# The even layer's output projection by seven block products in place of eight, for the tiles from the third on

## The chip, the cores and the metric

One core of one Trainium2 chip runs the kernel. The metric is the device time of one execution in microseconds (us). It was taken in three runs of the kernel before; lower is better.

## The reference

The reference is a trunk of two layers on 1024 tokens of width 1024, all in fp32. Layer 0 ("even") has three kinds of attention (latent, sliding window, memory), layer 1 ("odd") two. Each layer ends in the same way:

```python
y = concatenate([o_mla, o_swa, o_mem], axis=-1) @ w_out   # even: [1024, 1536] @ [1536, 1024]
x = x + rms_norm(y, norm_post[l])
# and the next layer begins with
h = rms_norm(x, norm_pre[l + 1])
```

Only the first of these lines, in layer 0, is computed in another way by the change: `y = o @ w_out` with 1536 terms for each of 1024 x 1024 outputs.

## The kernel before, in words

Work goes in blocks (stages) with a barrier between them. In each stage every engine has a program of its own, written out by hand in the order in which it runs, and engines wait for each other on counting semaphores. There is no planner in the stages of interest here. Tokens are cut into eight tiles of 128 (`QB` = 8). `oT` holds the attention output transposed, as 12 slices of 128 features by 1024 tokens (1536 features in all; a half is `H` = 6 slices). `wo(k)` is slice k of `w_out`, 128 rows by 1024 columns. `hT` holds the normalized input of a layer, transposed, eight slices of 128 features by 1024 tokens.

The even layer ends in `output_stage` (line 1095), called with 12 slices, and with `tail=first_halves`. For tile t:

- TensorE (line 1147) multiplies: 12 slices by two halves of 512 columns, 24 matmuls of 128x512, into the two PSUM banks 0 and 1 or 2 and 3, in turn. It waits until the tile two before has been read. Then it transposes the normalized row of tile t - 1 (line 1136), eight 128x128 pieces, into banks 4 to 7.
- ScalarE squares the row and sums it (1175), takes a root (1177), does the same for the new x (1181, 1183), and copies half of the transposed row into `hT` (1168).
- VectorE turns the sum into a mean (1192, 1194), scales the row by root and gain (1209), adds the skip input (1212, `res_done`), scales by the second root into `xn_w` (1220, `xn_done`), and copies the other half of the transposed row into `hT` (1198).
- SyncE loads the rest of the weights (1092), the gain, four weight slots of the next layer, and per tile the skip input (1119); it stores each tile (1122, 1124).
- GpSimd has nothing to do.

Every instruction in an engine's program waits behind those before it. TensorE ends with `tail(pe, 0)`: eight 128x512 products of the next layer's first weights with tiles 0 to 3 of `hT` (line 2075); then the transposes of tile 7; then `tail(pe, 1)`, eight more.

The odd layer ends in `output_by_sevens` (line 1226), with eight slices (half: four) and without a following norm. It takes tiles 0 and 1 as `output_stage` does (1269), and tiles 2 to 7 in three pairs. A pair is a 2 x 2 matrix of blocks (two tiles by two halves of the features) times a 2 x 2 matrix (two halves of the features by two halves of the columns), and is computed with seven block products in place of eight (Strassen in Winograd's form; line 1277), of sums of blocks: `S1` to `S4` on the left, `T1` to `T4` on the right. VectorE makes the left sums and `T1`, `T2` (1342 to 1357), GpSimd `T3` and `T4` (1333, 1336). The products go through six banks; ScalarE copies the first (1315), and VectorE adds the others (1389) into the rows `y_a`, `y_b` in SBUF. ScalarE squares them (1318, 1322, 1325), VectorE makes the mean (1371, 1406, 1410), scales (1375) and adds the skip input (1362).

Of the kernel before, what the change touches and what calls it, by code (L numbers as in the profile page):

```python
# [32 lines left out]
ALU = mybir.AluOpType  # L33
ACT = mybir.ActivationFunctionType
AX = mybir.AxisListType

P = 128
SEQ = 1024
D = 1024
MEM = 256  # L40
KT = D // P
QB = SEQ // P
HALF = 512
# [5 lines left out]
EPS = 1e-6  # L49
# [24 lines left out]
OUT_LAG = 2  # L74
LAG = 2
LOOK = 2


def make_constants():
# [24 lines left out]
def trunk(nc, a):  # L104
    ctx = ExitStack()

    def sb(name, width, dt=F32):
        return ctx.enter_context(nc.sbuf_tensor(name, [P, width], dt))
# [3 lines left out]
    def sem(name):  # L112
        layer_sems.append(nc.alloc_semaphore(name))
        return layer_sems[-1]
# [6 lines left out]
    ident = consts[:, C_ID:C_ID + P]  # L121
# [5 lines left out]
    hT = hT_t[:, :].rearrange("p (k t) -> p k t", k=KT)  # L127
    oT_t = sb("oT", 12 * SEQ)
    oT = oT_t[:, :].rearrange("p (k t) -> p k t", k=12)
    wsl_t = sb("w_slots", 4 * KT * P)  # L130
    wsl = wsl_t[:, :].rearrange("p (s k n) -> p s k n", s=4, k=KT)
    gains = sb("gains", 64)
    band = sb("band", HEADS * 256)
    small = sb("small", 256)
# [5 lines left out]
    def lasting(name, width, dt=F32):  # L140
        held = ExitStack()
        return held.enter_context(nc.sbuf_tensor(name, [P, width], dt)), held
    work, work_held = lasting("work", 24500)
    PS = ctx.enter_context(nc.psum_tensor("PS", [P, 8, HALF], F32))

    def carve(*widths):
        at, out = 0, []
        for w in widths:
            out.append(work[:, at:at + w])
            at += w  # L150
        assert at <= 24500, at
        return out

    x1_dram = nc.dram_tensor("x1_scratch", (SEQ, D), F32, kind="Internal").ap()
# [177 lines left out]
    def weight_queue(tag, jobs, kept=()):  # L332


        w_in = [kept_sem(f"{tag}w_in{s}") for s in range(4)]
        used = [n for n, job in enumerate(jobs) if job[0]]

        def send(sp, m):
            for dst, src in jobs[used[m]][0](wsl[:, m % 4]):
                sp.dma_start(dst, src).then_inc(w_in[m % 4], 16)  # L340
        return dict(w_in=w_in, used=used, send=send, first=lambda sp: [send(sp, m) for m in range(4)])
# [743 lines left out]
    def output_queue(tag, w_out, tiles, row_runs, wo, n_first):  # L1085

        wo_in = [sem(f"{tag}wo{k}") for k in range(tiles)]

        def send(sp, ks):
            for k in ks:  # L1090
                for r0, r, n in row_runs(k):
                    sp.dma_start(wo(k)[r0:r0 + n, :], w_out[r:r + n, :]).then_inc(wo_in[k], 16)
        return dict(wo_in=wo_in, send=send, first=lambda sp: send(sp, range(n_first)), rest=lambda sp: send(sp, range(n_first, tiles)))

    def output_stage(tag, w_out, tiles, row_runs, post_gain, x_src, out_dst, next_gain, wo, queue, also_load=None, tail=None):
# [13 lines left out]
        with nc.Block() as block:  # L1109
# [80 lines left out]
            def _(dve):  # L1190
# [5 lines left out]
                def copy(t):  # L1196
                    dve.wait_ge(tr_done, t + 1)
                    nc.vector.tensor_tensor(hT[:, 4:8, t * P:(t + 1) * P], PS[:, 5 + 2 * (t % 2), :].rearrange("p (k n) -> p k n", k=4),
                                            next_gain[:, 4:8].unsqueeze(2).to_broadcast([P, 4, P]), ALU.mult).then_inc(hev_dve, 1)
# [23 lines left out]
                if fused:  # L1223
                    copy(QB - 1)

    def output_by_sevens(tag, post_gain, x_src, out_dst, row_runs, wo, queue, left_sums, right_sums):


        xt_w, y_w, g_w, sq_w = carve(2 * D, 4 * D, D, D)
        xt, yt = xt_w.rearrange("p (s n) -> p s n", s=2), y_w.rearrange("p (s n) -> p s n", s=4)  # L1230
        stat, stat2 = small[:, 40:40 + QB], small[:, 50:50 + QB]
        H = KT // 2
        lo, hi = slice(0, HALF), slice(HALF, D)
        wo_in = queue["wo_in"]
        x_in, out_done = [sem(f"{tag}x{p}") for p in range(2)], [sem(f"{tag}out{p}") for p in range(4)]
        g_in, left_done, right_done, far_done = (sem(tag + n) for n in ("g", "left", "right", "far"))
        y_done, product, copied, summed, sq_done, part_sq, var_done, rt_done, scaled, res_done = (
            sem(tag + n) for n in ("y", "seven", "copied", "summed", "sq", "partsq", "var", "rt", "scaled", "res"))
        row = lambda t: PS[:, 2 * t:2 * t + 2, :].rearrange("p b n -> p (b n)")
        bank = lambda n: (4, 5, 6, 7, 0, 1)[n % 6]  # L1240
        emptied = lambda n: (summed, 6 * (n // 7) + n % 7) if n % 7 else (copied, n // 7 + 1)
        left = lambda t, half: oT[:, half * H:(half + 1) * H, t * P:(t + 1) * P]
        S1, S2, S3, S4 = ([left_sums[:, (4 * p + n) * HALF:(4 * p + n + 1) * HALF].rearrange("p (k n) -> p k n", k=H) for p in range(3)] for n in range(4))
        T1, T2, T3, T4 = (w.rearrange("p (k n) -> p k n", k=H) for w in right_sums)
# [250 lines left out]
    at = 7 * SEQ  # L1495
# [179 lines left out]
    queue = weight_queue("p0", even_jobs)  # L1675
# [131 lines left out]
    even_wo_w = work[:, 9 * SEQ:21 * SEQ]  # L1807
    even_wo = lambda k: even_wo_w[:, k * SEQ:(k + 1) * SEQ]
    assert 15 * SEQ <= even_top
    even_out = output_queue("o0", a["w_out_even"], 12, even_rows, even_wo, 6)  # L1810
    mla_plan = unit_plan([mla_track], 3, MLA_PT)
    mla_jobs = [mla_q(hf, 0, 0) for hf in range(2)] + [mla_k(0, 0), mla_v(0, 0)]
# [38 lines left out]
    for h in range(2 * PAIRS):  # L1851
        i, c = divmod(h, 2)
        swa_jobs += [query_times(swa_plan, 1, h, query_job("q_m", wsl[:, 3], q_mem, P, i, c), 2),
                     gate_times(swa_plan, 1, h, gate_job("gate_m", swa_gate_m, 8, i, c, swa_tmp))]
        if 2 <= h + 1 < 2 * PAIRS:
            i, c = divmod(h + 1, 2)
# [15 lines left out]
    work = sb("work_odd", 24500 - 8 * SEQ - 2 * 64)  # L1872
# [18 lines left out]
    at = 2 * SEQ  # L1891
# [204 lines left out]
    jobs = (odd_jobs + [first_query_job] + hidden_jobs + memory_jobs[:2] + [(None, hidden_turned, turned_out)]  # L2096
            + memory_jobs[2:4] + [(None, compressed, compressed_out)] + memory_jobs[4:])
    queue = weight_queue("p1", jobs)
    output_stage("o0", a["w_out_even"], 12, even_rows, a["norm_post"][0], a["x"], x1_dram, gains[:, 32:40], even_wo, even_out, queue["first"], tail=first_halves)
    nc.clear_and_free_semaphores(layer_sems)  # L2100
    nc.all_engine_barrier()
    layer_sems.clear()
# [103 lines left out]
    for h in range(2 * PAIRS):  # L2206
        i, c = divmod(h, 2)
# [7 lines left out]
    def nsa_late(sp, bias_done, fill_done, done_n):  # L2215
# [8 lines left out]
                    lead=3, free_banks=lambda s, job: [7], late_load=nsa_late, stagings=nsa_stagings, general_dve=nsa_general,  # L2224
                    setup_pool=nsa_clear, stage_us=4.0)
    output_by_sevens("o1", a["norm_post"][1], x1_dram, a["out"], odd_rows, odd_wo, odd_out, hT_t[:, 0:6 * SEQ],
                     (oT_t[:, 8 * SEQ:10 * SEQ], oT_t[:, 10 * SEQ:12 * SEQ], hT_t[:, 6 * SEQ:8 * SEQ], work[:, 13 * D:15 * D]))
    ctx.close()
# [6 lines left out]
def build(nc, arrays):  # L2235
    a = {}
    for name, v in arrays.items():
        ap = nc.dram_tensor(name, v.shape, mybir.dt.from_np(v.dtype), kind="ExternalInput").ap()
        a[name] = ap[0] if name in SQUEEZE else ap
    a["out"] = nc.dram_tensor("out", (1, SEQ, D), F32, kind="ExternalOutput").ap()[0]  # L2240
    trunk(nc, a)
# [11 lines left out]
```

## Time and profile before

| | |
|---|---|
| median of 3 runs | 1634.01 us (1631.46 to 1635.05) |
| the profiled execution's own time | 1630.37 us |
| its span (first to last instruction) | 1628.6 us |
| TensorE busy | 1577.5 us, 97% |
| VectorE, ScalarE, GpSimd busy | 578.6, 585.5, 522.7 us |
| the even layer's output projection | 714.0 to 899.7 us |
| the odd layer's output projection | 1518.6 us to the end |

The rows give a start and a duration in us, the engine (PE is TensorE's matmuls, PEld its weight loads, DVE VectorE, ACT ScalarE, POOL GpSimd, SPq the DMAs that SyncE issues), the line of the code, and what is written and read with shapes; x24 counts instructions that a row merges. An fp32 matmul has two records. The end of a matmul is modelled, so the distance of starts is what a matmul costs.

### The profile page before, as it was taken

To read this page: it belongs to the slowest core of one execution; us is meant where nothing else is said; L and a number is where in the kernel's file an instruction comes from. 1 tells how busy PE (TensorE), PEld (TensorE's weight loads), DVE (VectorE), ACT (ScalarE), POOL (GpSimd) and SP (SyncE) were. 2 spreads that over 40 slices of the span, in tenths; PEclk is the share of its full clock that TensorE was granted. 3 is DMA by queue.
4 is the path that set the end of the run, shared out by engine and by line. 5 is a ranking of instruction groups with operands and counts; after the bars stand their busy time and mean duration, and the time that the engine had idled before them with its cause. 6 is when DMAs were issued, how large, how long until landed. Compare 5 with 4: busy or idle time off the path is not lost. (4 is left out here: it accounts for less than half of the span.)

```text
span 1628.6 us, 21441 instructions
## 1 busy us (share of the span) xinstructions
PE 1577.5 (97%) x7512; PEld 948.4 (58%) x7512; DVE 578.6 (36%) x1742; ACT 585.5 (36%) x1570; POOL 522.7 (32%) x498
## 2 busy tenths in 40 slices
PE   6999999999999999999999999999999999999997
PEld 5665556555555555544444487667667667667443
DVE  3453645443122222212222301134444344444634
ACT  4132445443333333311112112245546445455211
POOL 0012435344332322320000200255656556556400
PEclk9999999999999999999999999999999999999999
DMA  8512110000501010042110821210010010100322
GB/s 241 140 65 39 23 24 4 21 1 1 130 13 40 14 40 14 1 137 83 52 52 26 215 63 55 63 27 14 1 40 14 1 38 17 27 14 1 130 78 78
DMA packets 110436, 82.98 MB, mean 51 GB/s; under 512 B 51392, under 2 KB 99648, under 8 KB 109920
## 3 DMA queue, kind: packets, MB, share of 16 engines
q1 hardware_dynamic: 107776, 71.82, 16.1%
q0 software_dynamic: 2384, 9.08, 2.0%
q8 instruction: 62, 1.02, 0.3%
q14 instruction: 70, 0.57, 0.1%
q10 hardware_dynamic: 144, 0.49, 0.1%
HBM read 68.27 MB, written 11.01 MB: 49 GB/s over the span
## 5 line engine op out<-in xcount | busy, mean ns | idle before, releaser
L763 PE MATMUL PS<-hT,w_slots 128*128 128x512 f32 x864 | 409.5, 595 | 4.8 <-DVE queries L1977 1.8
L998 POOL TENSOR_SCALAR work_odd<-work_odd 128x64 f32<-128x64 f32 (+8 forms) x224 | 260.1, 1174 | 202.3 <-DVE work_odd L1066 169.8
L998 POOL TENSOR_SCALAR work<-work 128x256 f32<-128x256 f32 (+7 forms) x160 | 196.0, 1226 | 339.9 <-DVE work L1063 339.7
L763 PEld LDWEIGHTS PS<-hT,w_slots 128*128 128x128 f32 x864 | 148.9, 191 | 110.1 <-issue 108.7
L1045 DVE CUSTOM_DVE_ANT_0 PS<-PS,work_odd 128x64 f32<-128x64 f32 (+4 forms) x192 | 105.3, 558 | 188.5 <-PE PS L903 178.9
L959 ACT ACTIVATE work<-PS 128x256 f32<-128x256 f32 (+3 forms) x192 | 80.4, 432 | 252.8 <-PE PS L931 252.4
L1147 PE MATMUL PS<-work,oT 128*128 128x512 f32 x384 | 166.0, 592 | 0.7 <-PEq L830 0.7
L959 ACT ACTIVATE work_odd<-PS 128x384 f32<-128x384 f32 (+3 forms) x228 | 99.5, 461 | 177.7 <-PE PS L931 176.7
L903 PE MATMUL PS<-keys,queries 128*128 128x512 f32 (+4 forms) x512 | 139.5, 395 | 0.0
L968 ACT ACTIVATE work_odd<-PS,work_odd 128x64 f32<-128x64 f32 (+8 forms) x224 | 123.5, 556 | 29.7 <-DVE work_odd L1045 27.9
L1147 PEld LDWEIGHTS PS<-work,oT 128*128 128x128 f32 x384 | 72.4, 190 | 89.3 <-issue 89.3
L903 PEld LDWEIGHTS PS<-keys,queries 128*128 128x128 f32 x512 | 84.4, 191 | 51.2 <-issue 39.0
L968 ACT ACTIVATE work<-PS,work 128x257 f32<-128x257 f32 (+9 forms) x160 | 91.7, 573 | 38.0 <-DVE work L1054 25.7
L931 PE MATMUL PS<-consts,work_odd 128*128 128x128 f32 x624 | 98.4, 279 | 1.4 <-POOL work_odd L998 1.2
L165 PE MATMUL PS<-hT,w_slots 128*128 128x512 f32 x224 | 96.9, 593 | 0.7 <-PEq L203 0.7
L1054 DVE TENSOR_REDUCE work<-PS 128x1 f32<-128x256 f32 (+7 forms) x96 | 62.1, 646 | 67.5 <-PE PS L903 62.6
L931 PEld LDWEIGHTS PS<-consts,work_odd 128*128 128x128 f32 x624 | 70.9, 141 | 22.6 <-issue 14.6
L931 PE MATMUL PS<-consts,work 128*128 128x128 f32 x472 | 82.1, 282 | 1.8 <-POOL work L998 0.9
L920 PE MATMUL PS<-work_odd 128*64 128x128 f32 x1184 | 78.8, 278 | 5.0 <-ACT work_odd L959 5.0
L903 PE MATMUL PS<-work 128*128 128x256 f32 (+5 forms) x224 | 74.1, 425 | 3.3 <-issue 1.8
L920 PEld LDWEIGHTS PS<-work_odd 128*64 128x64 f32 x1184 | 63.3, 137 | 19.5 <-issue 8.5
L165 PEld LDWEIGHTS PS<-hT,w_slots 128*128 128x128 f32 x224 | 42.4, 190 | 53.0 <-issue 53.0
(274 smaller groups left out, 1959.5 us busy)
## 6 DMA issues: line engine op xcount, KB each, us to landing
w_slots<-w_mem_kv SPq DMA_DIRECT2D x16, 512.0 KB, 4.1
w_slots<-w_in_odd SPq DMA_DIRECT2D x13, 512.0 KB, 4.0
work<-x SPq DMA_DIRECT2D x8, 512.0 KB, 8.9
w_slots<-w_in_even SPq DMA_DIRECT2D x8, 512.0 KB, 4.2
w_slots<-w_in_even SPq DMA_DIRECT2D x16, 256.0 KB, 3.9
work<-w_out_even SPq DMA_DIRECT2D x8, 512.0 KB, 6.2
work_odd<-x SPq DMA_DIRECT2D x8, 512.0 KB, 4.5
x_scratch<-work_odd SPq DMA_DIRECT2D x8, 512.0 KB, 2.9
```

The lines of the kernel that those rows point to most:

```text
L165: ins = nc.tensor.matmul(PS[:, b + c, :], w[:, k, :], hT[:, k, c * HALF:(c + 1) * HALF], start=k == 0, stop=k == KT - 1)
L763: return nc.tensor.matmul(PS[:, bank, :], w[:, m, :], hT[:, m, cut], start=m == 0, stop=m == KT - 1)
L903: ins = nc.tensor.matmul(PS[:, u["bank"] + b, o:o + w], q, u["tr"]["k_ap"](u, p, c, w), start=n == 0, stop=n == len(qs) - 1)
L920: ins = nc.tensor.matmul(o, tr["v_ap"](b, hf, kind, t), pt_sb[:, cell * P:(cell + 1) * P], start=b["first"] and hf not in seen, stop=b["la ...
L931: ins = nc.tensor.transpose(PS[:, TP[grp["g"] % 2], x * P:(x + 1) * P], p_sb[:, col:col + P], ident)
L959: nc.scalar.activation(pt_sb[:, grp["cell"] * P:grp["cell"] * P + w], PS[:, TP[grp["g"] % 2], 0:w], ACT.Copy).then_inc(ev_done, 1)
L968: ins = nc.scalar.activation(p_sb[:, p["p"]:p["p"] + w], part_logits(u, p), ACT.Exp, scale=-1.0, bias=negmax[:, p["col"]:p["col"] + 1], ac ...
L998: ins = nc.gpsimd.tensor_scalar(cut, cut, coef[:, p["col"]:p["col"] + 1], None, ALU.mult)
L1045: ins = nc.vector.tensor_tensor_reduce(out=lg, in0=lg, in1=u["tr"]["bias"](p), scale=1.0, scalar=3e38, op0=ALU.add, op1=ALU.min, accum_out=mn)
L1054: ins = nc.vector.tensor_reduce(out=mn, in_=lg, op=ALU.min, axis=AX.X)
L1147: ins = nc.tensor.matmul(PS[:, 2 * (t % 2) + c, :], oT[:, k, t * P:(t + 1) * P], wo(k)[:, c * HALF:(c + 1) * HALF], start=k == 0, stop=k = ...
```

## The change

`output_stage` is replaced, for the even layer, by a new function with the same program for tiles 0 and 1 and block products for tiles 2 to 7. It has 12 slices, so a block product has six matmuls. Between the products it transposes the rows that are ready: tile b - 2 after the second product of the pair (a, b), tile a after the seventh. At the end one half of the tail comes ahead of the last transposes, the other behind them; which half comes first is exchanged.

The sums of blocks need room. The right ones (18 pieces of 128x512) lie in ten free pieces of the work buffer, which grows by 520 columns, in four 2 x 256 pieces of `hT` at tiles 6 and 7 (not yet written then) and in four 2 x 256 pieces of `oT` at tiles 0 and 1 (read by then). `T3` goes in place, over the right half of `wo(0)` to `wo(5)`, and the left sum `S3` over the first half of tile b in `oT`. The other left sums lie in `hT` at tiles 4 and 5 for the first two pairs, in `oT` at tiles 2 and 3 for the third. There are four banks for products, since the other four hold transposes. Left sums of the next pair are made by VectorE during the present pair; GpSimd makes the in-place `T3` and then `T4`, after tile 1's products.

```diff
-    output_stage("o0", a["w_out_even"], 12, ..., even_wo, even_out, queue["first"], tail=first_halves)
+    right_slots = [free_w[:, n * HALF:(n + 1) * HALF] for free_w in even_free for n in range(free_w.shape[1] // HALF)]
+    right_slots += [hT[:, 2 * n:2 * n + 2, 6 * P:8 * P] for n in range(4)]
+    right_slots += [oT[:, 2 * n:2 * n + 2, 0:2 * P] for n in range(4)]
+    even_output_by_sevens("o0", 12, even_rows, ..., even_wo, even_out,
+                          (right_slots[0:6], right_slots[6:12], right_slots[12:18]), (even_left_1, even_left_1, even_left_3), queue["first"], first_halves)

+        bank = lambda n: n % 4
+        emptied = lambda n: (summed, 6 * (n // 7) + n % 7) if n % 7 else (copied, n // 7 + 1)
+        T1, T2, T4 = right
+        def row_sum(n, p):                       # on VectorE
+            a, b = 2 * p, 2 * p + 1
+            s1, s2, s4 = left_sums[p - 1]
+            if n == 0:
+                ins = nc.vector.tensor_tensor(s1, left(b, 0), left(b, 1), ALU.add)
+            elif n == 1:
+                ins = nc.vector.tensor_tensor(s2, s1, left(a, 0), ALU.subtract)
+            elif n == 2:
+                ins = nc.vector.tensor_tensor(left(b, 0), left(a, 0), left(b, 0), ALU.subtract)
+            else:
+                for j in range(H):
+                    ins = nc.vector.tensor_tensor(s4[j], left(a, 1)[:, j, :], s2[:, j, :], ALU.subtract)
+            return ins.then_inc(left_done, 1)

+            # TensorE, after tiles 0 and 1 and transposes(0)
+                def block_product(n, a_of, b_of):
+                    if n >= 4:
+                        pe.wait_ge(*emptied(n - 4))
+                    for j in range(H):
+                        moving = b_of(j)
+                        ins = nc.tensor.matmul(like(PS[:, bank(n), :], moving), a_of(j), moving, start=j == 0, stop=j == H - 1)
+                    ins.then_inc(product, 1)
+                for p in range(1, 4):
+                    a, b, n = 2 * p, 2 * p + 1, 7 * (p - 1)
+                    if p == 1:
+                        pe.wait_ge(scaled, 1)
+                    block_product(n, lambda j: left(a, 0)[:, j, :], lambda j: wo(j)[:, lo])
+                    pe.wait_ge(left_done, 4 * (p - 1) + 2)
+                    if p == 1:
+                        pe.wait_ge(right_done, H)
+                    block_product(n + 1, lambda j: s2[:, j, :], lambda j: T2[j])
+                    transposes(b - 2)
+                    block_product(n + 2, lambda j: s1[:, j, :], lambda j: T1[j])
+                    pe.wait_ge(left_done, 4 * p)
+                    block_product(n + 3, lambda j: s4[j], lambda j: wo(H + j)[:, hi])
+                    block_product(n + 4, lambda j: left(a, 1)[:, j, :], lambda j: wo(H + j)[:, lo])
+                    if p == 1:
+                        pe.wait_ge(far_done, H)
+                    block_product(n + 5, lambda j: left(b, 0)[:, j, :], lambda j: wo(j)[:, hi])
+                    if p == 1:
+                        pe.wait_ge(far_done, 2 * H)
+                    block_product(n + 6, lambda j: left(b, 1)[:, j, :], lambda j: T4[j])
+                    transposes(a)
...
+                tail(pe, 1)
+                transposes(QB - 1)
+                pe.wait_ge(*emptied(20))
+                tail(pe, 0)

+            # GpSimd
+                pool.wait_ge(right_done, H)
+                pool.wait_ge(y_done, 2)
+                for j in range(H):
+                    nc.gpsimd.tensor_tensor(wo(j)[:, hi], wo(H + j)[:, hi], wo(j)[:, hi], ALU.subtract).then_inc(far_done, 1)
+                for j in range(H):
+                    nc.gpsimd.tensor_tensor(T4[j], wo(H + j)[:, lo], T2[j], ALU.subtract).then_inc(far_done, 1)

+            # VectorE, per pair; finish(t) is the mean, scaling, skip addition and second scaling of a tile
+                    add_product(1, y_b[:, lo], y_a[:, lo]).then_inc(summed, 1)
+                    dve.drain()
+                    copy(b - 2)
+                    add_product(2, y_b[:, hi], y_b[:, lo]).then_inc(summed, 1)
+                    dve.drain()
+                    add_product(3, y_a[:, hi], y_b[:, hi]).then_inc(summed, 1)
+                    if p < 3:
+                        row_sum(0, p + 1)
+                    add_product(4, y_a[:, lo], y_a[:, lo]).then_inc(summed, 1)
+                    if p < 3:
+                        dve.drain()
+                        row_sum(1, p + 1)
+                    finish(a, y_a)
+                    add_product(5, y_b[:, hi], y_b[:, hi])
+                    add_product(5, y_b[:, lo], y_b[:, lo]).then_inc(summed, 1)
+                    if p < 3:
+                        row_sum(2, p + 1)
+                        row_sum(3, p + 1)
...
+                    add_product(6, y_b[:, lo], y_b[:, lo]).then_inc(summed, 1)
+                    finish(b, y_b, part[:, b:b + 1])
+                    copy(a)
```

Before the pairs, VectorE makes the four row sums of pair 1, the six pieces of `T1` and the six of `T2`, then finishes tiles 0 and 1. ScalarE's program is that of the two stages before put together: copy of the first product, squares, roots, and the copies of transposed rows.

## Rows read from the trace of the kernel before

**Rows 1.** The page: busy time, share and count; granted clock in 40 slices.
```profile
PE 1577.5 (97%) x7512; PEld 948.4 (58%) x7512; DVE 578.6 (36%) x1742; ACT 585.5 (36%) x1570; POOL 522.7 (32%) x498
...
PEclk9999999999999999999999999999999999999999
```

**Rows 2.** Busy time by stretch: PE, PEld, DVE, ACT, POOL; clock, DMA share, GB/s.
```profile
755.20:884.90 129.70, 129.70 (x344) 60.43 (x343) 26.97 (x48) 22.66 (x61) 0.00 (x0) 1.00 0.13 45
```

**Rows 3.** Waits of TensorE and of its weight loads, 714 to 901 us.
```profile
PE PS L1147 <- PEq L830: 0.7, 1, 0.7
...
PEld PS L1136 <- DVE work_odd L1220: 0.3, 1, 0.3
```

**Rows 4.** Timeline, TensorE, 735 to 780 us: start, duration, engine, line, operation, count.
```profile
756.20 20.77 PE L1147 MATMUL PS<-work,oT 128*128 128x512 f32 x48
776.80 1.04 PE L1136 MATMUL PS<-consts,work_odd 128*128 128x128 f32 x8
777.67 2.74 PE L1147 MATMUL PS<-work,oT 128*128 128x512 f32 x6
```

**Rows 5.** Timeline, end of the even layer's output stage.
```profile
885.05 7.03 PE L2075 MATMUL PS<-hT,w_slots 128*128 128x512 f32 x16
...
890.76 0.75 DVE L1220 TENSOR_SCALAR work_odd<-work_odd,small 128x1024 f32<-128x1024 f32 x1 [0.27 <-ACT small L1183]
...
891.57 0.14 PEld L1136 LDWEIGHTS PS<-consts,work_odd 128*128 128x128 f32 x1 [0.32 <-DVE work_odd L1220]
891.92 1.04 PE L1136 MATMUL PS<-consts,work_odd 128*128 128x128 f32 x8
...
892.79 7.03 PE L2075 MATMUL PS<-hT,w_slots 128*128 128x512 f32 x16
...
901.64 13.97 PE L2075 MATMUL PS<-hT,w_slots 128*128 128x512 f32 x32 [1.81 <-PEq L2101]
```

**Rows 6.** Three 512-column sums (odd stage); weight DMAs and VectorE's first work (even stage).
```profile
1522.36 1.89 DVE L1346 TENSOR_TENSOR hT<-hT,oT 128x512 f32<-128x512 f32 x3
...
713.99 4.46 SPq L1092 DMA_DIRECT2D work<-w_out_even  x8
...
work<-w_out_even SPq DMA_DIRECT2D x4, 512.0 KB, 6.8
...
736.22 0.15 DVE L1192 TENSOR_SCALAR small<-small 128x1 f32<-128x1 f32 x1 [22.56 <-ACT work_odd L1175]
```

**Rows 7.** Timeline, VectorE and GpSimd together in the odd layer's output stage.
```profile
1533.09 4.64 DVE L1357 TENSOR_TENSOR oT<-work_odd,oT 128x512 f32<-128x512 f32 x4
1537.66 0.14 DVE L1371 TENSOR_SCALAR small<-small 128x1 f32<-128x1 f32 x1
...
1539.68 1.49 DVE L1362 TENSOR_TENSOR work_odd<-work_odd 128x1024 f32<-128x1024 f32 x1
...
1533.86 6.23 POOL L1336 TENSOR_TENSOR work_odd<-work_odd,oT 128x512 f32<-128x512 f32 x4 [2.60 <-DVE oT L1357]
```

**Rows 8.** Timeline, VectorE, tile 1 of the even stage: scaling, second scaling.
```profile
757.38 1.28 DVE L1209 SCALAR_TENSOR_TENSOR work_odd<-PS,small,work_odd 128x1024 f32<-128x1024 f32 x1 [0.27 <-ACT small L1177]
...
761.91 0.75 DVE L1220 TENSOR_SCALAR work_odd<-work_odd,small 128x1024 f32<-128x1024 f32 x1 [0.27 <-ACT small L1183]
```

**Rows 9.** Timeline, first pair of the odd stage: sixth product, VectorE's sums and scalings.
```profile
1564.93 3.60 PE L1277 MATMUL PS<-hT 128*128 128x512 f32 x8
...
1565.13 0.69 DVE L1389 TENSOR_TENSOR work_odd<-work_odd,PS 128x512 f32<-128x512 f32 x1 [2.75 <-PE PS L1277]
...
1567.74 1.28 DVE L1375 SCALAR_TENSOR_TENSOR work_odd<-work_odd,small 128x1024 f32<-128x1024 f32 x1 [0.27 <-ACT small L1302]
...
1572.59 0.69 DVE L1389 TENSOR_TENSOR work_odd<-work_odd,PS 128x512 f32<-128x512 f32 x1
...
1574.79 1.28 DVE L1375 SCALAR_TENSOR_TENSOR work_odd<-work_odd,small 128x1024 f32<-128x1024 f32 x1 [0.27 <-ACT small L1302]
```

**Rows 10.** One line's instructions: duration min/median/max in ns, first and last start.
```profile
L2021 PE MATMUL PS<-work_odd,oT x64: 379/379/380, 987.5 to 1001.1; 128*126 128x256 f32 x64
```

More of the change, by code:

```diff
@@ L76 @@
 LOOK = 2
+WORK = 24500 + 520
 def make_constants():
@@ L142, in lasting @@
         return held.enter_context(nc.sbuf_tensor(name, [P, width], dt)), held
-    work, work_held = lasting("work", 24500)
+    work, work_held = lasting("work", WORK)
     PS = ctx.enter_context(nc.psum_tensor("PS", [P, 8, HALF], F32))
@@ L1809, in trunk @@
     assert 15 * SEQ <= even_top
+    FREE, FREE_AT = 2 * SEQ, 21 * SEQ
+    MORE_AT = FREE_AT + 6 * HALF
+    even_free = (work[:, 7 * D:7 * D + FREE // HALF * HALF], work[:, FREE_AT:FREE_AT + (10 - FREE // HALF) * HALF])
+    even_more = work[:, MORE_AT:MORE_AT + 2 * P]
+    assert MORE_AT + 2 * P <= WORK and FREE_AT + (10 - FREE // HALF) * HALF <= WORK
     even_out = output_queue("o0", a["w_out_even"], 12, even_rows, even_wo, 6)
@@ L2098, in trunk @@
     queue = weight_queue("p1", jobs)
-    output_stage("o0", a["w_out_even"], 12, even_rows, a["norm_post"][0], a["x"], x1_dram, gains[:, 32:40], even_wo, even_out, queue["first"], tail=first_halves)
+    right_slots = [free_w[:, n * HALF:(n + 1) * HALF] for free_w in even_free for n in range(free_w.shape[1] // HALF)]
+    right_slots += [hT[:, 2 * n:2 * n + 2, 6 * P:8 * P] for n in range(4)]
+    right_slots += [oT[:, 2 * n:2 * n + 2, 0:2 * P] for n in range(4)]
+    assert len(right_slots) == 18
+    even_left_1 = (hT[:, 0:6, 4 * P:5 * P], hT[:, 0:6, 5 * P:6 * P],
+                   [hT[:, 6 + n // 2, (4 + n % 2) * P:(5 + n % 2) * P] for n in range(4)] + [even_more[:, n * P:(n + 1) * P] for n in range(2)])
+    even_left_3 = (oT[:, 0:6, 2 * P:3 * P], oT[:, 6:12, 2 * P:3 * P], [oT[:, n, 3 * P:4 * P] for n in range(6)])
+    even_output_by_sevens("o0", 12, even_rows, a["norm_post"][0], a["x"], x1_dram, gains[:, 32:40], even_wo, even_out,
+                          (right_slots[0:6], right_slots[6:12], right_slots[12:18]), (even_left_1, even_left_1, even_left_3), queue["first"], first_halves)
     nc.clear_and_free_semaphores(layer_sems)
```

159 lines of the change are left out of this document (added).

## The prediction

> **What bounds the kernel now.** I first read the page's busy shares: TensorE is busy 1577.5 of 1628.6 us, and its granted clock stands at the upper level (2.4 GHz) in every slice [rows 1]. Then the busy time by stretch: the output projection of the even layer (line 1147 for the products, 1136 for the transposes) fills 755.2 to 884.9 us without a gap, with VectorE busy 27 us of 129.7 and GpSimd idle [rows 2]. Last the list of waits of TensorE from 714 to 901 us: the only ones are 0.7 us at the entry of the block, and 0.3 us of its weight loads ahead of the last transposes [rows 3]. So the reader is to see a stage in which the other engines hide behind TensorE: a product taken away here shortens the span one for one, until VectorE's chain, which gives TensorE the rows to transpose, comes late. The question is how much slack that chain has.
>
> **Price of one product.** One tile of 24 products begins at 756.20 and its transposes at 776.80 [rows 4]: 20.60 / 24 = 0.858 us for a 128x512 fp32 product (two records each). The eight transposes after it take 777.67 - 776.80 = 0.87, with rounding 0.88 us.
>
> **What is removed.** Tiles 2 to 7, in three pairs. A pair has 2 x 24 = 48 products before and 7 x 6 = 42 after: 3 x 6 x 0.858 = 15.4 us less. The transposes (eight tiles) and the 16 products of the tail keep their number. A pair becomes 42 x 0.858 + 2 x 0.88 = 37.8 us; tiles 0 and 1 and the transposes of tile 0 keep their times, so the first block product starts at 756.20, where the products of tile 2 start now [rows 4]. By this the three pairs end at 756.20 + 113.4 = 869.6, where before it was 885.05 [rows 5].
>
> **Added ahead of the first block product.** On VectorE: row sums of pair 1 (three of 768 columns, six of 128), 6 + 6 sums of weights of 512 columns. Three 512-column sums took 1.89 us, 0.6 each [rows 6]; scaled by columns, 768 are about 0.9, 128 an estimated 0.2 to 0.3 (a part of the time does not scale): 2.7 + 1.2 to 1.8 + 7.2 = about 11.5 us. The last six wait for weights that SyncE issues from 713.99 to 718.45 and that land some 7 us after their issue [rows 6], so they end near 729 us. VectorE's next work is at 736.22 [rows 6]; nothing is lost. Were that cover gone, a tile's epilogue would start some us later, with 20 us of products ahead of its reader.
>
> **Added on GpSimd.** 12 sums of 512 columns, from the end of tile 1's products (about 755.5). Four took 6.23 us, 1.56 each [rows 7]; 1.55 to 1.75 each gives 19 to 21 us, done by 777. Their readers are the sixth product (starts at S + 26.6 where S = 756.20 is the pair's start: 782.8, needs six of them) and the seventh (788.0, all twelve). Slack 11 us: it holds up to 2.7 us for one sum.
>
> **What VectorE pays for GpSimd.** In the odd layer's stage, four SBUF sums of 512 columns beside GpSimd's took 4.64 us against 4 x 0.6: those that overlapped took up to 1.6, one GpSimd instruction. A 1-column operation went through in 0.14 there, and a 1024-column add that came at the end of GpSimd's work took 1.49 instead of 1.23 [rows 7]. Tile 1's epilogue now runs in that stretch. Its scaled row is ready at 761.91 + 0.75 = 762.66 [rows 8]. Its skip addition (two SBUF inputs) and perhaps the scaling can each wait for one GpSimd sum: 0 to 3.2 us, I take 1.6: 764.3. TensorE loads the weights of a transpose 0.35 us before it runs (891.57, 891.92) [rows 5], for these at 756.20 + 2 x 5.15 - 0.35 = 766.15. No loss, at either end of that bound.
>
> **The slack of the chain in a pair.** The odd layer's stage already runs this pattern, with products of four terms. After its fifth product (next one starts 1564.93) VectorE's sum starts at +0.20, and its scaling 2.61 after that (1565.13 to 1567.74), ScalarE's square and root between them [rows 9]. From the scaling to the end of the normalized row, which only the even stage has, it is 757.38 to 762.66, 5.28 us [rows 8]. So the pair's first row is ready at E5 + 0.20 + 2.61 + 5.28 = E5 + 8.1, with E5 = S + 26.6. Its transposes want weights at S + 36.9 - 0.35 = S + 36.6; row ready at S + 34.7: slack 1.8 us. Then VectorE adds the sixth product twice (2 x 0.69 [rows 9], overlapped 1.3), makes two row sums of the next pair (0.9 + 1.2 to 1.8), the variance part (0.2), the seventh product's sum, starting at S + 38.2 to 38.8. From there 2.20 to the scaling (1572.59 to 1574.79) [rows 9] and 5.28 on: S + 45.7 to 46.3. Its transposes are after two products of the next pair, weights at S + 37.8 + 10.3 - 0.35 = S + 47.8. Slack 1.5 to 2.1 us. Banks: there are four for products instead of six, but a bank comes round after four products of 5.15 us; the copy of a first product is done by about S + 7.3 or, in later pairs, S + 9.8, and is wanted at S + 21.5. Stores and skip loads land within 5 us of their issue at the row's end, with over 10 us to spare for all but one store, whose reader is not TensorE's next step. ScalarE has the same kinds of operations as in the odd stage.
>
> **The end.** In the last pair no row sums are left, and the seventh product's end (869.6 - 0.88 = 868.75) sets the sum at 868.95. The row is ready at + 2.20 + 5.28 = 876.43. TensorE has the last transposes of the pair and eight tail products until 869.6 + 6.87 = 876.50, and wants weights 0.35 us before that. In the kernel before weights went at 891.57, the row at 891.51, and no time was lost (885.05 + 6.87 = 891.92) [rows 5]. Here the weights go at 876.48: a wait of 0.3 us. The other eight tail products follow, as before, and the drain and barrier (892.79 + 6.87 to 901.64) are the same.
>
> **Operand shapes.** Eight of the 18 weight sums lie as two runs of 256 columns (two of the second matrix, six of the fourth), so 8 x 3 = 24 products read a moving operand in two runs; the trace has no such product. Nearest row: 256-column products come every (1001.1 - 987.5) / 63 = 0.216 us a record [rows 10], half of the 0.429 of a 512-column one. So two runs, even handled as two products, cost nothing to within 0.01 us: 0 to 0.2 us in sum. The other end is that a split operand streams at half rate, 24 x 0.858 = 20.6 us. I take 0, as the row is far nearer; a gain is excluded, as columns are the same.
>
> A rule speaks against this edit. The Trainium skill, Advanced Engine Details and Errata, PSUM Cachelines, says "Any non-contiguous AP significantly slows down matmuls". The output in PSUM stays contiguous here, so by the narrow reading it costs nothing, and by the wide one it is the second rival below; no row shows which.
>
> **Sum.** -15.44 + 0.31 + 0 = -15.1 us. The profiled execution took 1630.37 us with a span of 1628.6; by its own time it becomes 1615.3 (span 1613.5). The median shown, 1634.01, lies 3.6 above that execution; I carry the difference: 1618.9 us, -0.92%. A change of under 0.2% (3.3 us) can hardly be told from none here.
>
> **Rivals.**
> 1. Most of it is returned as waits ahead of the transposes of tile 1: if each of the seven VectorE operations of that epilogue waits for a GpSimd sum (7 x 1.6 = 11.2), the row comes at 773.9 and TensorE stands 7.7 us: 1626.6. Against: the 1-column operation at 0.14 beside GpSimd [rows 7]. Chance 0.04.
> 2. Slower than before: the 24 split products stream at half rate. Price 20.6 - 15.1 = +5.5: 1639.5. It decides from 0.63 us extra for each (1.49 for 0.858). For: nothing in the trace has such an operand; against: the 256-column row. Chance 0.04.
> 3. VectorE's chain in each pair is longer than I add up, by 3 to 4 us (the 128-column sums at 0.7 instead of 0.25, or drains that wait for more): less 1.5 to 2.1 of slack, about 1.5 us at each of two or three places: 1620.5 to 1624. Chance 0.10.
> 4. The change doesn't do what it says: the stage is shorter by 15, but the next stage waits for that time on something with a clock of its own (its loads are issued after the barrier, as is all else, so I see none). 1630 to 1634. Chance 0.02.
> The forecast has 0.80.
>
> **Numbers.** Range: the forecast's own is 1615.3 (by the profiled execution's time) to 1620; with rival 3 it reaches 1623. Faster 0.93 (forecast, rivals 1 and 3, less a little), same 0.03, slower 0.04.
>
> **What the changed profile would show.** Products of the new stage: 144 - 18 = 126 block products for tiles 2 to 7, each 0.858 us apart, split operands too (step: shapes). The first block product at 756.2, the tail at 869.6 (step: removal). TensorE waits for VectorE's row only ahead of the last transposes, 0.3 us (steps: chain, end). GpSimd done by 777, and tile 1's skip addition or scaling up to 1.6 longer, no more. I am wrong if records of the split operand are above 0.6 us apart, if TensorE waits at the second transposes of each pair, or if the odd layer's first products start later than 886.6.

## The result, and the profile after

The changed kernel took 1613.41 us (median of 4 executions, 1610.83 to 1616.37), the kernel before 1632.74 beside it (4, 1630.31 to 1635.05): ratio 0.9882, 95% interval 0.9859 to 0.9906. That is 19.3 us faster, where 15.1 was forecast; it is 5.5 us below the forecast time of 1618.9 and 1.9 us below the range's lower end of 1615.3. The profiled execution took 1613.0 us; its span is 1611.2, 17.4 less than before and 2.3 below the forecast's 1613.5.

"The columns" is from here on short for the time of the products taken away or put back: 0.858 us for each product of 512 columns.

TensorE's timeline of the new stage (start, duration, engine, line, what, count). Line 1306 is the block products, 1288 the transposes, 2334 the tail and then the next stage:

```profile
756.05 5.32 PE L1306 MATMUL PS<-work,oT 128*128 128x512 f32 x12
...
766.36 1.04 PE L1288 MATMUL PS<-consts,work_odd 128*128 128x128 f32 x8
...
787.83 1.88 PE L1306 MATMUL PS<-hT,oT 128*128 128x512 f32 x4
789.55 3.60 PE L1306 MATMUL PS<-oT 128*128 128x512 f32 x8
792.98 1.04 PE L1288 MATMUL PS<-consts,work_odd 128*128 128x128 f32 x8
793.86 5.32 PE L1306 MATMUL PS<-work,oT 128*128 128x512 f32 x12
...
869.46 7.03 PE L2334 MATMUL PS<-hT,w_slots 128*128 128x512 f32 x16
876.33 1.08 PE L1288 MATMUL PS<-consts,work_odd 128*128 128x128 f32 x8
877.25 7.03 PE L2334 MATMUL PS<-hT,w_slots 128*128 128x512 f32 x16
886.15 13.97 PE L2334 MATMUL PS<-hT,w_slots 128*128 128x512 f32 x32 [1.87 <-PEq L2368]
```

A pair takes 793.86 - 756.05 = 37.81 us (37.8 forecast). The seventh product, whose moving operand (the right matrix, `T4`) is all split in two runs of 256 columns, takes 792.98 - 787.83 = 5.15, as any other. The tail starts at 869.46 (869.6), the next stage at 886.15 (886.6), where it was 901.64 [rows 5]: 15.5 us less, 0.15 of it from ahead of the first block product. From that product (756.20 before, 756.05 after) to the next stage it is 145.44 us before and 130.10 after, 15.34 less. The list of TensorE's waits, 714 to 905 us, has no wait for another engine's data; the last transposes' weight loads stood 0.7 us, behind matmuls still running:

```profile
PE PS L2334 <- PEq L2368: 1.9, 1, 1.9
PE PS L1296 <- PEq L831: 0.7, 1, 0.7
...
PEld PS L1288 <- DVE work_odd L1426: 0.7, 1, 0.7
```

VectorE and GpSimd in the first pair (timeline): tile 1's skip addition and scaling beside GpSimd's sums, the end of the chain of tile 2 (790.03), and of tile 3 (800.93). The second line gives shortest, median and longest of the six sums of the first line, in ns: the longest took 2.28 us, the median 1.29.

```profile
755.50 8.86 POOL L1391 TENSOR_TENSOR work<-work 128x512 f32<-128x512 f32 x6 [44.50 <-PE PS L1296]
...
L1391 POOL TENSOR_TENSOR work<-work x6: 1257/1286/2277, 755.5 to 762.7; 128x512 f32<-128x512 f32 x6
...
769.30 2.51 POOL L1393 TENSOR_TENSOR oT<-work,hT 128x512 f32<-128x512 f32 x2
...
758.63 1.70 DVE L1419 TENSOR_TENSOR work_odd<-work_odd 128x1024 f32<-128x1024 f32 x1
...
762.26 0.98 DVE L1426 TENSOR_SCALAR work_odd<-work_odd,small 128x1024 f32<-128x1024 f32 x1 [0.27 <-ACT small L1360]
...
790.03 0.75 DVE L1426 TENSOR_SCALAR work_odd<-work_odd,small 128x1024 f32<-128x1024 f32 x1 [0.27 <-ACT small L1360]
...
800.93 0.75 DVE L1426 TENSOR_SCALAR work_odd<-work_odd,small 128x1024 f32<-128x1024 f32 x1 [0.27 <-ACT small L1360]
```

So the stage gave what its columns say, 15.44 us, less 0.10 at its end. The other 1.9 us of the span lie behind it: from the next stage's first product to the end it is 1628.6 - 901.64 = 726.96 us before and 725.05 after, with the same code. The place shows in the timeline at the entry of the odd layer's attention, first before, then after:

```profile
1043.52 3.26 PE L763 MATMUL PS<-hT,w_slots 128*128 128x512 f32 x4 [0.88 <-DVE oT L770]
1045.79 1.81 PE L903 MATMUL PS<-keys,queries 128*128 128x512 f32 x2
1047.43 1.03 PE L763 MATMUL PS<-hT,w_slots 128*128 128x512 f32 x2
```

```profile
1028.04 1.95 PE L764 MATMUL PS<-hT,w_slots 128*128 128x512 f32 x4 [0.88 <-DVE oT L771]
1029.43 1.02 PE L904 MATMUL PS<-keys,queries 128*128 128x512 f32 x2
1030.30 1.02 PE L764 MATMUL PS<-hT,w_slots 128*128 128x512 f32 x2
```

The same six records follow the same wait of 0.88 us and take 3.91 us before, 2.26 after: 1.65 us. The busy shares by stretch, with the granted clock (third from the right), show what differs; first before, then after:

```profile
1040.00:1050.00 10.00, 8.80 (x22) 4.03 (x20) 4.95 (x27) 3.60 (x17) 4.48 (x7) 0.83 0.00 1
```

```profile
1024.50:1034.50 10.00, 8.79 (x30) 4.18 (x29) 4.87 (x27) 4.43 (x20) 4.79 (x7) 1.00 0.01 2
```

The mean of 0.83 over 10 us is a stretch at the lower level (1.2 GHz) among the upper. Three theories for the 1.9 us, and for the 4 us by which the medians moved more than the columns: **chance** (any execution of either program has such stretches, more or fewer), **structure** (the new stage spares them), **place** (they depend on when the later stages' waits come, which the change moves).

### The profile page after: what moved, and what is told of

It reads as the page before. It is cut to its first block and busy times, and to the rows that moved or that the text cites. A ratio compares the mean times of both kernels' runs of the same rounds, so it can differ in the third digit from the quotient of the medians.

```text
span 1611.2 us, 21478 instructions
## 1 busy us (share of the span) xinstructions
PE 1560.4 (97%) x7476; PEld 940.5 (58%) x7476; DVE 613.4 (38%) x1805; ACT 589.2 (37%) x1579; POOL 540.0 (34%) x510
## 5 line engine op out<-in xcount | busy, mean ns | idle before, releaser
L1046 DVE CUSTOM_DVE_ANT_0 PS<-PS,work 128x257 f32<-128x257 f32 (+1 forms) x64 | 26.6, 417 | 121.9 <-PE PS L904 119.9
L932 PEld LDWEIGHTS PS<-consts,work 128*128 128x128 f32 x472 | 55.0, 142 | 27.5 <-issue 20.1
```

What stands on the lines that cost most here:

```text
L932: ins = nc.tensor.transpose(PS[:, TP[grp["g"] % 2], x * P:(x + 1) * P], p_sb[:, col:col + P], ident)
L1046: ins = nc.vector.tensor_tensor_reduce(out=lg, in0=lg, in1=u["tr"]["bias"](p), scale=1.0, scalar=3e38, op0=ALU.add, op1=ALU.min, accum_out=mn)
```

## The experiments

**The two kernels again.** Unchanged. The first two runs were measured together, the other two each at another time and on another chip, always with the kernel before beside them.

> The kernel before against itself, to see what executions of one program differ by. Theory A (the change is worth its columns, 15.4 us, and the other 2 to 4 us are stretches of lower granted clock that fall by chance): ratio 1.000 with an interval of some 0.001, and executions with a lower mean clock are longer, by about 1.7 us for each 0.001. Theory B (the change takes such stretches away): the same ratio, but the mean clock of all these executions is lower than that of the changed kernel in the same call.

> The changed kernel as it is, in five more rounds. Theory A: ratio 0.9905 (15.4 of 1631), mean clocks spread as those of the kernel before. Theory B: ratio 0.988 (19.3 of 1632.7, as in the first measurement), and mean clocks higher by 0.001 to 0.002 than those of the kernel before in nearly every round. Third possibility (the columns are worth less, and waits of the chain of VectorE take some back in executions other than the profiled one): ratio 0.992 or more.

> The changed kernel again, for the 1 to 4 us beyond the columns: so far 1613.4 against 1630.3, 16.9 us, of which 15.4 are columns. Chance theory (stretches of lower clock fall in any execution of either kernel): with more executions ratio 0.9905, mean clock as that of the kernel before (0.994). Place theory (the stretches depend on when the waits of the later stages come, which the change moves by 15.4 us): ratio 0.9895, mean clock again 0.995 to 0.996.

> The changed kernel beside it, on the same chip. Place theory: mean 1613.5, clock 0.9955 to 0.9965, 7 to 8 us below the other. Chance theory: 5.15 us below the other, with clocks of the same mean.

The kernel before against itself: ratio 1.0007 (0.9996 to 1.0019), 1628.35 to 1635.08 us. Its longest executions, 1635.08, 1634.83 and 1633.87, had mean clocks of 0.990 to 0.991, the others 0.994 to 0.997: about 1 us for each 0.001, not the 1.7 expected. The changed kernel: 0.9900 (0.9885 to 0.9916), 0.9910 (0.9895 to 0.9926), 0.9907 (0.9893 to 0.9920). The mean of the three, 0.9906, is 15.4 us of 1630. Its 14 executions here have a mean of 1614.4 us (1614.2 with the first four), the 40 of the kernel before beside them 1630.0: 15.6 us. The mean clocks are 0.995 and 0.994. The first measurement's before, with four executions around 1632.7, was an upper draw.

The profiles show where executions of one program differ. The stage here is the stretch from the first block product (tile 2's first product in the kernel before) to the next stage's first product. `null_before` is the kernel before again, the last three are the changed kernel again:

| profile | first product | next stage | the stage, us | behind it, us |
|---|---|---|---|---|
| before | 756.20 | 901.64 | 145.44 | 726.96 |
| null_before | 758.89 | 904.34 | 145.45 | 723.76 |
| after | 756.05 | 886.15 | 130.10 | 725.05 |
| again_after | 758.07 | 888.17 | 130.10 | 723.33 |
| after_more | 755.67 | 885.77 | 130.10 | 723.93 |
| after_beside | 761.45 | 891.55 | 130.10 | 723.85 |

The stage takes the same time in every profile of a kernel, to 0.01 us, and is 15.34 us shorter with the change. All of the spread lies in code that the change doesn't touch: up to 5.8 us ahead of the stage, up to 3.2 us behind it. The kernel before alone differs by 3.2 us behind its stage, more than the 1.9 us to be explained. This speaks for chance.

**The eighth product brought back.** All of the new structure stays; only the last product of each pair runs twice.

```diff
-                def block_product(n, a_of, b_of):
+                def block_product(n, a_of, b_of, twice=False):
...
-                    for j in range(H):
+                    for j in [*range(H)] * (1 + twice):
...
-                    block_product(n + 6, lambda j: left(b, 1)[:, j, :], lambda j: T4[j])
+                    block_product(n + 6, lambda j: left(b, 1)[:, j, :], lambda j: T4[j], twice=True)
```

> The changed kernel with the last product of each pair done twice over (the second overwrites the first with the same), so that TensorE again has eight products to a pair: 3 x 6 x 0.858 = 15.4 us of columns come back, and all else of the new structure stays. Theory A: the time of the kernel before, ratio 0.9995 to 1.0005, by the span 15.4 more than the changed kernel. Theory B (the structure itself lifts the clock): ratio 0.998, still 2 to 4 us below the kernel before. Third possibility (the structure costs something beside TensorE): ratio above 1.001.

Measured 0.9999 (0.9989 to 1.0008), median 1630.0, clock 0.994. With the columns back, the kernel takes the time of the one before, within 0.1% (1.6 us) either way. In its profile the stage is 904.13 - 758.57 = 145.56 us long, 15.46 more than without the extra products, whose columns are 15.44:

```profile
758.57 5.32 PE L1306 MATMUL PS<-work,oT 128*128 128x512 f32 x12
...
904.13 4.10 PE L2334 MATMUL PS<-hT,w_slots 128*128 128x512 f32 x9 [1.87 <-PEq L2368]
```

So the structure theory falls. The extra product also gives the other engines 5 us more cover in each pair. That sums, copies and four banks cost nothing without it is shown by the changed kernel's own profile, with no wait of TensorE between the products.

**One or two pairs with eight products,** `twice=p == 1`, `twice=p <= 2`, then `twice=p == 3`.

> The same in pair 1 only: 5.15 us of columns are back. Columns alone: 1620.0, ratio 0.9937. Chance theory: within 0.001 of that, clock 0.994. Place theory: a residue of its own, as in the run with two.

> The last product done twice in pairs 1 and 2 only: 10.3 of the 15.4 us of columns are back. Columns alone: 1614.9 + 10.3 = 1625.2 if the before of this call has 1630.3, ratio 0.9968. Chance theory: within 0.001 of that, clock 0.994. Place theory: the residue against the columns and the mean clock differ from those of the changed kernel and of the one with all three (which had 0.0 us residue and 0.994).

> One extra product again, 5.15 us of columns, but in pair 3 in place of pair 1; what comes after the stage is shifted by the same 5.15 us. With it in pair 1 the mean time was 7.9 us above the changed kernel's and the mean clock 0.9926 against 0.9958. Place theory (the clock's stretches depend on when the later stages' waits come): the same again, 1620.5 to 1622 by the mean, clock 0.992 to 0.9935. Chance theory: 1618.6, clock 0.995 to 0.996. Rival that the extra product of pair 1 itself cost more than its columns (it runs beside GpSimd's sums): as the chance theory.

| extra products in | columns, us | ratio (interval) | mean, us (executions) | mean clock |
|---|---|---|---|---|
| none | 0 | 0.9906 (mean of three, above) | 1614.2 (18) | 0.995 |
| pair 1 | 5.15 | 0.9959 (0.9945 to 0.9973) | 1621.4 (5) | 0.9926 |
| pair 3 | 5.15 | 0.9932 (0.9919 to 0.9946) | 1619.5 (5) | 0.9948 |
| pairs 1, 2 | 10.3 | 0.9964 (0.9952 to 0.9976) | 1623.0 (6) | 0.9965 |
| all three | 15.4 | 0.9999 (0.9989 to 1.0008) | 1630.2 (11) | 0.9939 |

After the first two of these the place theory looked good: pair 1 alone cost 7 us and was low in clock, pairs 1 and 2 together 9, with a high clock. The same shift from pair 3 then gave 5.3 us and 0.9948, against the 0.992 to 0.9935 and 1620.5 to 1622 that the place theory had asked for. The changed kernel beside it had a mean of 1615.9 us at 0.9938, where the place theory had asked for 1613.5 at 0.9955 to 0.9965: only 3.6 us less, by 5 executions each with a spread of some 2 us. So the place theory is not shown, and chance fits. In the profiles the stage is 135.26, 135.24 and 140.41 us long for pair 1, pair 3 and pairs 1 and 2: 5.16, 5.14 and 10.31 more than 130.10, which is the columns. Pair 1's extra product thus costs nothing of its own beside GpSimd's work. Behind the stage the profile for pair 1 has 726.78 us and that for pair 3 723.34, at the same shift. What decides in one execution whether the clock falls at such a place stays open.

**How much cover the stage has.** GpSimd with one or two more sums ahead of each of its twelve (the comments are not in the code):

```diff
+                    for _ in range(1):        # 2 in the second kernel
+                        idle_sum(j)           # T4[j] = wo(H + j)[:, lo] - T2[j]
+                        pool.drain()
```

> The changed kernel with one more sum of 512 columns on GpSimd ahead of each of its twelve (24 in all, the extra ones write what the real ones write later). By the rows after (1.48 us for a sum of the third matrix, 1.27 of the fourth): sixth done at 755.5 + 6 x 2.75 = 772, twelfth at 787.2. The slack theory (GpSimd has 11 to 16 us of cover): TensorE's seventh product asks at 787.5, so no or nearly no wait, and the span stays at 1611 +- 2. The rival that GpSimd's work already costs something (port shared with VectorE): VectorE's additions of two SBUF inputs grow over a longer stretch, and the transposes of tile 1 or tile 2 wait by 1 us or more.

> The same with two more sums ahead of each (36 in all). Slack theory: sixth at 755.5 + 6 x 4.02 = 779.6, still ahead of its reader at 782.3; twelfth at 779.6 + 18 x 1.27 = 802.5, 15 us behind the reader's 787.5: TensorE waits 15 us once, on GpSimd, and the span is 1626. The rival (products have more cover than the order of waits shows, or GpSimd is slowed by VectorE): another wait than 13 to 18 us.

Both waited longer than expected. Timelines with one more: the last four of GpSimd's 24 sums, VectorE's skip addition of tile 2, and TensorE behind them:

```profile
783.69 2.00 POOL L1390 TENSOR_TENSOR oT<-work,hT 128x512 f32<-128x512 f32 x1
785.84 2.10 POOL L1400 TENSOR_TENSOR oT<-work,hT 128x512 f32<-128x512 f32 x1
787.88 2.27 POOL L1390 TENSOR_TENSOR oT<-work,hT 128x512 f32<-128x512 f32 x1
790.29 1.30 POOL L1400 TENSOR_TENSOR oT<-work,hT 128x512 f32<-128x512 f32 x1
...
786.87 2.14 DVE L1426 TENSOR_TENSOR work_odd<-work_odd 128x1024 f32<-128x1024 f32 x1
...
791.64 3.78 PE L1306 MATMUL PS<-hT,oT 128*128 128x512 f32 x4 [3.75 <-POOL oT L1400]
795.21 4.88 PE L1306 MATMUL PS<-oT 128*128 128x512 f32 x8
799.93 1.04 PE L1288 MATMUL PS<-consts,work_odd 128*128 128x128 f32 x8
```

Beside VectorE's epilogue of tile 2 a GpSimd sum of 1.27 us takes 2.0 to 2.3, so the twelfth comes at 791.6 in place of 787.2: each holds up the other. Besides, the seventh product, after its 3.75 us of wait, takes 799.93 - 791.64 = 8.29 us for 5.15, with a granted clock of 0.66 from 790 to 800 us. With two more sums the wait was 21.95 us, not 15, and the span 1638.6. The unchanged kernel, whose GpSimd is done at 771.8, is clear of this by 16 us.

**The slack of VectorE's chain.** More sums of 128 columns in the first two pairs, 24 and then 12:

```diff
                         row_sum(2, p + 1)
+                        for _ in range(4):    # 2 in the second kernel
+                            for j in range(H):
+                                nc.vector.tensor_tensor(left_sums[p][2][j], left(2 * p + 2, 1)[:, j, :], left_sums[p][1][:, j, :], ALU.subtract)
+                            dve.drain()
                         row_sum(3, p + 1)
```

> The changed kernel with the six 128-column sums of VectorE made four times more (24 extra sums, about 4 x 1.2 = 4.9 us) ahead of the seventh product's sum in the first two pairs. The chain theory: the rows of tiles 3 and 5, ready 2.1 us ahead of TensorE's weight load (801.68 against 803.81 in the first pair), come 2.8 us late; TensorE waits 2.8 us twice, for VectorE, at the second transposes of pairs 2 and 3, and the span grows by 5.5 to 1617. The rival (the chain has more slack, since the copies and sums behind it absorb): no wait and no growth. The rival the other way (a late row holds back the next chain too): over 8 us.

> As the run with 24 extra sums of 128 columns on VectorE in each of the first two pairs, but with 12 (2.75 us). That run's waits of 2.9 and 3.3 us cost 6.1 and 4.8 us, since TensorE's granted clock fell behind each. Here the row is late by 2.75 - 2.1 = 0.6 us: two waits of 0.6. If a wait costs itself alone: 1.3 us in the stage. If each also brings a stretch at the lower level: 4 us or more in the stage, and a granted clock under 1 between 800 and 860 us.

TensorE's timeline, 24 sums:

```profile
806.64 1.88 PE L1306 MATMUL PS<-hT 128*128 128x512 f32 x4
811.42 1.97 PE L1288 MATMUL PS<-consts,work_odd 128*128 128x128 f32 x8 [2.90 <-DVE work_odd L1426]
813.19 10.87 PE L1306 MATMUL PS<-work,hT 128*128 128x512 f32 x20
823.89 1.88 PE L1306 MATMUL PS<-work 128*128 128x512 f32 x4
```

```profile
810.00:820.00 10.00, 8.57 (x19) 4.59 (x20) 3.00 (x6) 2.86 (x10) 0.00 (x0) 0.66 0.25 86
820.00:830.00 10.00, 10.00 (x25) 4.47 (x24) 2.24 (x3) 0.00 (x0) 0.00 (x0) 1.00 0.00 0
```

The last two lines are the busy time by stretch, the granted clock third from the right. The wait is 2.90 us, as the chain says (2.8). But the transposes behind it take 1.77 us for 0.87, and the next 20 records 10.70 for 8.59: the pair is 43.87 us long in place of 37.81, so 6.1 us for 2.9 of wait. The second wait, 3.28 us, cost 4.8. Of the 14.7 us by which the span grew (1625.9, where 1617 was expected) 10.9 lie in the stage; 4.2 came ahead of it, in unchanged code. With 12 sums:

```profile
805.97 1.09 PE L1288 MATMUL PS<-consts,work_odd 128*128 128x128 f32 x8 [0.16 <-DVE work_odd L1426]
...
844.52 1.09 PE L1288 MATMUL PS<-consts,work_odd 128*128 128x128 f32 x8 [0.53 <-DVE work_odd L1426]
845.45 20.77 PE L1306 MATMUL PS<-work,oT 128*128 128x512 f32 x48
```

Two waits of 0.2 and 0.5 us, pairs of 38.18 and 38.55, so 0.4 and 0.7 us lost and a granted clock of 1.00 from 800 to 860 us: span 1612.9. The chain of waits is as forecast, to half a microsecond; the price of a wait is not what its length says.

## Why the prediction was wrong, and where it was right

- **Price and number of products: right.** 0.858 us each, 18 fewer. The clearest proof is the kernel with them back, at 0.9999.
- **Work ahead of the pairs: right.** Done at 726.5 us (729 said), next use at 736.08, no wait of TensorE.
- **GpSimd: nothing lost, as said; its size was off.** 1.48 and 1.27 us a sum on average, where the sum took 1.55 to 1.75 from rows of the odd stage; alone a sum took 1.26 to 1.31, and what raises the first average is mainly one of 2.28. Done at 771.8 instead of 775 to 777. Tile 1's addition took 1.70 (1.22 before) and its scaling 0.98 (0.75): 0.7 us of delay, inside the 0 to 3.2, below the 1.6 taken. Rival 1 (every operation waits, 7.7 us) is out: the 1-column ones took 0.15. The Trainium skill, SBUF — State Buffer, Who interferes with whom, says that a VectorE instruction with two SBUF inputs contends with a GpSimd instruction that reads SBUF, and that `tensor_scalar` can contend in its two-port modes. The trace agrees, with 1.70 us for 1.22 and 0.98 for 0.75.
- **The chain in a pair: right.** Rows ready at S + 34.7 (790.78) and S + 45.6 (801.68), said S + 34.7 and S + 45.7 to 46.3. The 24 extra sums brought the wait that this slack gives. Rival 3 is out.
- **Split operands: right.** 5.15 us for a product. Rival 2 (+20.6 us) is out. The wide reading of the sentence on non-contiguous patterns in Advanced Engine Details and Errata, PSUM Cachelines, of the Trainium skill does not hold for a moving operand in two runs of 256 fp32 columns; of the output in PSUM no run here says anything.
- **The end: off by 0.2 us.** The row was ready at 876.26 and the transposes ran at 876.33, 6.87 after the tail's start, so with no wait; they took 0.92 us for 0.87. From the tail's start to the next stage it is 16.69 us after and 16.59 before: 0.10 lost, 0.31 said. A weight load given 0.35 us ahead before is not needed that early; I had taken a habit for a need.
- **The step that failed: carrying the median's 3.6 us, and the range around it.** The prediction took the three times shown (1634.01) as the kernel's level and added the difference to what the profiled execution gives: 1618.9. Over 40 executions the kernel before has a mean of 1630.0, so 1634.01 was an upper draw, and the profiled 1630.37 lay near the level, by luck: the profiled executions of the changed kernel took 1611.5 to 1617.2. Started from there the forecast is 1615.3, the value that the text itself gives "by its own time", against 1613.4 measured then and a mean of 1614.2 over all 18. The range's lower end was put at that very value, so it left out the spread of the executions themselves, some 2 us each way (standard deviations 1.9 and 2.3), which comes with the granted clock at about 1 us for 0.001. The page gives the clock as a 9 in every slice, which stands for 0.90 or more, and I read "upper level in every slice"; the mean over the span was 0.994, and the stretches by 10 us had 0.83 at 1040 us and 0.91 at 1520 us.

The gain is thus 15.3 us in the stage and 15.4 to 15.6 by the times (forecast 15.1); what the first measurement had beyond that, some 4 us, vanished with more executions. Why the clock falls behind the wait of 0.88 us at 1043 us in one execution and not in the next was not settled.

## What to carry to other kernels

Where one engine is busy without a gap and the others have cover, work taken from it comes off the time one for one; prove it by putting only that work back, and measure the cover by adding work to each of the others. Take the level of a kernel from many executions, not from a median of three or one profiled execution, and give the range the spread of single executions. Compare profiles stage by stage: a stage can repeat to 0.01 us where the whole time spreads by some us. Keep a chain's slack above the point where the busy engine waits some microseconds, since such a wait can cost twice its length.

## What was not expected of the hardware

- A wait of TensorE of 2.90 us was followed by matmuls at half pace for a few microseconds: 6.1 us in all, granted clock 0.66 from 810 to 820 us, where the wait ends at 811.42. Waits of 3.28 and 3.75 us cost 4.8 and 7.1, one of 21.95 cost 24.0. Waits of 0.16 and 0.53 us cost 0.4 and 0.7 us, with the clock at the upper level.
- A wait of 0.88 us at the entry of a stage was followed by the lower level in four of the fourteen profiles (before, two of those with products added, and the one with two more GpSimd sums) and not in the others, at the same instructions. The wait of 0.72 us ahead of tile 0's products was followed by it in one of fourteen (the kernel with all three products added: granted clock 0.66 from 714.7 to 719.7 us, 1.7 us lost).
- A GpSimd sum of two 128x512 fp32 inputs takes 1.26 to 1.31 us alone; beside VectorE's two-input additions 1.8 to 2.3, and the addition 1.70 to 2.15 for 1.22.
